# Up-projection as seven products of quarter blocks, in three passes of 704 rows

## The diff under test

A pass has 704 rows, in two halves of 352. The up-projection of two neighbouring column blocks is a 2x2 product of blocks (D in two halves of four chunks, rows in two halves), made by Winograd's form of Strassen's method: seven products of 12 matmuls of 128x352 each per pair of blocks, over four sums of weight quarters (`combine`, on POOL) and four sums of row quarters (once per pass, on DVE). The seven slots of weights are single and serve the gate half (h = 0) and the value half (h = 1) in turn. ACT makes the high parts, POOL the sums and the low parts. Products that several outputs share are accumulated in one PSUM bank and copied out on the way (`take`), then added to another bank (`join`).

```diff
-HALF = ROWS // 2
-NS, SUB = 3, HALF // 3
+PASSES = 3
+R = ROWS // PASSES
+SUB = R // 2
+NP = 7
+HK = KC // 2
+def combine(pool, slot, raw, up_plain, s2, ready, base):
+    a11, a12, a21, a22 = raw[:, 0:HK, 0:P], raw[:, HK:KC, 0:P], raw[:, 0:HK, P:2 * P], raw[:, HK:KC, P:2 * P]
+    if slot == S1:
+        pool.tensor_tensor(up_plain[:, S1], a21, a22, ALU.add).then_inc(ready, 1)
+    elif slot == S2:
+        pool.wait_ge(ready, base + 1)
+        pool.tensor_tensor(s2[:, :, :], up_plain[:, S1], a11, ALU.subtract).then_inc(ready, 1)
...
 # phase_feed, gpsimd
+            def low(it, h, slot):
+                base = NP * it if h else NP * (it - 1)
+                pool.wait_ge(up_high[h], base + slot + 1)
+                pool.tensor_tensor(up_lo[:, slot], whole(slot, raw_up[:, h], up_plain, s2), up_hi[:, slot].bitcast(F32), ALU.subtract).then_inc(up_ready[h], 1)
             def body(it):
+                if not first(it):
+                    prepare(it, 0, (A11, S1, S2, A12, S3, A22, S4))
+                prepare(it, 1, (A11,))
+                if not first(it):
+                    split_down(it - 1)
+                prepare(it, 1, (S1, S2, A12, S3, A22, S4))
 # phase_feed, tensor
+            def product(it, h, slot):
...
+                if slot in (S2, S3, A22):
+                    pe.wait_ge(taken[h], 4 * it + {S2: 1, S3: 2, A22: 3}[slot])
+                if slot == S4:
+                    pe.wait_ge(joined[h], 3 * it + 2)
+                out = ps_u[:, h, bank, 0:SUB]
+                for k in range(HK):
                     for n, (a, b) in enumerate(((up_hi, nhi), (up_hi, nlo), (up_lo, nhi))):
+                        ins = pe.matmul(out, a[:, slot, k, :], b[:, slot, k, :], start=(begins and k == 0 and n == 0), stop=(k == HK - 1 and n == 2),
+                                        skip_group_check=True)
+            def body(it):
+                for slot in (A11, S1, S2, A12, S3):
+                    product(it, 0, slot)
+                product(it, 1, A11)
+                product(it, 0, A22)
+                product(it, 0, S4)
+                if not first(it):
+                    down(it - 1, range(0, PARTIALS - 1))
+                for slot in (S1, S2, A12, S3):
+                    product(it, 1, slot)
+                if not first(it):
+                    down(it - 1, range(PARTIALS - 1, PARTIALS))
+                product(it, 1, A22)
+                product(it, 1, S4)
 # phase_feed, scalar
             def body(it):
+                if not first(it):
+                    base(it - 1, 1, 0)
+                    high(it, 0, (S4,))
+                take(it, 0, A11)
+                high(it, 1, (A11,))
+                take(it, 0, S2)
+                if not first(it):
+                    round_a(it - 1)
+                take(it, 0, S3)
+                take(it, 1, A11)
+                take(it, 0, A22)
+                base(it, 0, 1)
...
+                take(it, 1, A22)
+                if not last:
+                    high(it + 1, 0, (A22,))
+                base(it, 1, 1)
 # phase_feed, vector
+            def finish(it):
+                history(it, 1)
+                convolve(it, 1, 1, 1)
+                convolve(it, 1, 1, 0)
+                join(it, 1, S4)
+                convolve(it, 1, 0, 1)
+                convolve(it, 1, 0, 0)
+                keep_history(it, 1)
+                multiply(it)
+                low_a(it, 1)
             def body(it):
+                if not first(it):
+                    finish(it - 1)
+                    dve.wait_ge(convolved[1], 2 * it)
+                load_taps(it)
+                join(it, 0, A12)
+                if not first(it):
+                    low_a(it - 1, 0)
+                join(it, 0, S1)
+                history(it, 0)
+                convolve(it, 0, 1, 1)
+                convolve(it, 0, 1, 0)
+                join(it, 0, S4)
+                if not first(it):
+                    add(it - 1, (0, 1))
+                convolve(it, 0, 0, 1)
+                if not first(it):
+                    add(it - 1, (2, 3))
+                convolve(it, 0, 0, 0)
+                keep_history(it, 0)
+                if not first(it):
+                    add(it - 1, range(4, PARTIALS - 1))
+                join(it, 1, A12)
+                join(it, 1, S1)
+                if not first(it):
+                    add(it - 1, range(PARTIALS - 1, PARTIALS))
 # program
-        for ch in range(2):
+        for ch in range(PASSES):
```

More of the change, by code:

```diff
@@ L987, in _ @@
             sp.wait_ge(stored, 16 * len(BLOCKS))
-            load_mixed(sp, t, 0, keep["feed"][0], keep["feed"][2]["mixed"], range(KC - 1, KC))
+            load_mixed(sp, t, 0, keep["feed"][0], keep["feed"][2]["mixed"], LATE_CHUNKS)
         @block.gpsimd
@@ L1398, in _ @@
             divide(BLOCKS[NB], 2)
[L1401 to L1404 removed]
+PASSES = 3
+R = ROWS // PASSES
+SUB = R // 2
+LAST = SEQ - R * (PASSES - 1)
+EDGES = [(a, min(a + P, R)) for a in range(0, R, P)]
+NP = 7
+HK = KC // 2
+NIT = FT // 2
+B11, T1, T2, B21, T3, T4, B22 = range(NP)
+A11, S1, S2, A12, S3, A22, S4 = range(NP)
 def first(i):
@@ L1423, in iterations, with ends_apart, is_last @@
         steps.done = start + (count - (peel - 1)) * per
+def ends_apart(eng, body, count, peel=1):
+    for i in range(peel):
+        body(i)
+    with eng.Fori(peel, count - 1) as i:
+        body(i)
+    body(count - 1)
+def is_last(i, count):
+    return isinstance(i, int) and i == count - 1
 def row_tiles(ch, starts):
     tiles = []
-    cuts = sorted(set(starts) | ({PROMPT_1} if ch else set()) | {HALF})
+    last = ch == PASSES - 1
+    cuts = sorted(set(starts) | ({LAST} if last else set()) | {R})
     for lo, hi in zip(cuts[:-1], cuts[1:]):
@@ L1433, in row_tiles, with quarter @@
             w = min(P, hi - a)
-            sample = ch == 1 and a >= PROMPT_1
-            tiles.append((a, w, "sample" if sample else "prompt", a - PROMPT_1 if sample else HALF * ch + a))
-    return tiles
-def phase_mix(nc, t, ch, ident, ones, hT, nhi, nlo, raw_up, up_hi, up_lo, diag, begun):
+            sample = last and a >= LAST
+            tiles.append((a, w, "sample" if sample else "prompt", a - LAST if sample else R * ch + a))
+    return tiles
+def quarter(raw, slot):
+    rows = slice(HK, KC) if slot in (A12, A22) else slice(0, HK)
+    cols = slice(P, 2 * P) if slot == A22 else slice(0, P)
+    return raw[:, rows, cols]
@@ L1501, in _ @@
             iterations(pool, body, KC // 2, steps=st, peel=2)
[L1502 to L1508, removed]
+            raw = raw_up[:, 0]
+            pool.wait_ge(up_loaded[0], 16)
+            for slot in (A11, S1, S2, A12, S3, A22, S4):
+                if slot == A12:
+                    pool.wait_ge(product[0], KC // 2)
+                if slot == A22:
+                    pool.wait_ge(product[1], KC // 2)
+                if slot == S1:
+                    combine(pool, S1, raw, up_plain, s2, up_combined, 0)
+                    combine(pool, S2, raw, up_plain, s2, up_combined, 0)
+                    pool.wait_ge(up_combined, 2)
+                elif slot in (S3, S4):
+                    combine(pool, slot, raw, up_plain, s2, up_combined, 0)
+                    pool.wait_ge(up_combined, COMBINED[slot])
+                src = whole(slot, raw, up_plain, s2)
+                pool.tensor_tensor(up_hi[:, slot], src, ones[:, 0:1].unsqueeze(1).broadcast_to([P, HK, P]), ALU.mult).then_inc(up_high, 1)
+                pool.wait_ge(up_high, slot + 1)
+                pool.tensor_tensor(up_lo[:, slot], src, up_hi[:, slot].bitcast(F32), ALU.subtract).then_inc(up_ready, 1)
+            pool.wait_ge(up_ready, NP)
+            pool.wait_ge(up_loaded[1], 16)
         @block.tensor
@@ L1618, in phase_feed @@
[L1618 to L1622, removed]
+        with ExitStack() as place:
+            work = Pool_(nc, place, f"ffn{ch}").sb("work", [P, KC, R])
@@ new lines, in phase_feed @@
+        gv = m.sb("gv", [P, 2, 2, R])
+        a_hi, a_lo = m.sb("a_hi", [P, 2, R], F32R), m.sb("a_lo", [P, 2, R], F32R)
+        up = m.sb("up", [P, 2, R + 4])
+        sums = m.sb("sums", [P, 3, SUB])
+        p1, u2, u3 = (sums[:, n, :] for n in range(3))
+        taps = m.sb("taps", [P, 8, 2])
+        idle = m.sb("idle", [P, 2])
+        ps_u, ps_d = m.ps("ps_u", [P, 2, 3, 512]), m.ps("ps_d", [P, 2, 512])
+        two = lambda name: [m.sem(f"{name}{u}") for u in range(2)]
+        raw_loaded, combined, up_high, up_ready = two("raw_loaded"), two("combined"), two("up_high"), two("up_ready")
@@ L1629, in phase_feed, with pieces @@
-        out_tiles = row_tiles(ch, [0])
+        y_turned, y_kept, stored = m.sem("y_turned"), m.sem("y_kept"), two("stored")
+        y_rows = work[:, :, :].rearrange("p c n -> p (c n)")
+        BANK_A, BANK_C, BANK_E = range(3)
+        PARTIALS = KC * 2
+        last_pass = ch == PASSES - 1
+        runs = [(0, LAST, 2), (LAST, R, 4)] if last_pass else [(0, R, 2)]
```

(191 more changed lines are left out.)

283 lines of the change are left out of this document (137 added, 146 removed).

## The program it belongs to

```python
def out_and_ffn(x, a_pool, a_attn, a_mem, conv_hist, lw):
    h = x + jnp.concatenate([a_pool, a_attn, a_mem], axis=-1) @ lw['w_out']
    n = rms_norm(h, lw['norm2'])
    up = n @ lw['w_up']                                # (rows, 1024) @ (1024, 5632)
    T = up.shape[1]
    ext = jnp.concatenate([conv_hist, up], axis=1)     # causal convolution over rows, width 3
    c = lw['conv_b']
    for j in range(CONV_W):
        c = c + ext[:, j:j + T] * lw['conv_w'][j]
    g, val = jnp.split(c, 2, axis=-1)
    y = h + (jax.nn.silu(g) * val) @ lw['w_down']
    return y, ext[:, -(CONV_W - 1):]
```

## The kernel as it stood

| what | value |
|---|---|
| time, median of 3 runs | 3262.91 us (3257.75 to 3263.11) |
| profiled execution: its span | 3261.1 us |
| mean granted TensorE clock | 0.958 of full speed |
| PE matmul busy | 2991.8 us (92%), 18794 matmuls |
| DVE busy | 2006.0 us (62%) |
| POOL busy | 1275.2 us (39%) |
| ACT busy | 1161.8 us (36%) |
| first and last matmul of the up-projection start at | 1495.9 and 3200.2 us |

### One profiled run, no edit

How to read it: one execution, slowest core, us unless ns; L and a number is a source line. 1 busy time by engine, 2 the same in 40 slices (tenths; PEclk the granted TensorE clock), 3 DMA queues, 4 the chain that set the end, 5 groups by cost and what they waited for, 6 DMA issues and landing times. The chain is left out here.

```text
span 3261.1 us, 49598 instructions
## 1 busy us (share of the span) xinstructions
PE 2991.8 (92%) x18794; PEld 2820.1 (86%) x18794; DVE 2006.0 (62%) x3899; ACT 1161.8 (36%) x2031; POOL 1275.2 (39%) x590
## 2 busy tenths in 40 slices
PE   7999995788899799898999999998888999999997
PEld 5888874677888689797999999998788999999996
DVE  5665663787777877405655666655127667666664
ACT  4333334776878676412221112221212211222112
POOL 0000003788899771245433343332145334433320
PEclk7999996999999899898999999999989999999998
DMA  4222225321211010321111111101331111111101
GB/s 170 89 86 86 86 97 154 87 62 38 56 38 49 11 49 16 107 85 56 62 39 39 39 49 53 51 26 53 113 98 39 39 39 44 59 51 39 39 13 55
DMA packets 166245, 200.47 MB, mean 61 GB/s; under 512 B 27967, under 2 KB 140900, under 8 KB 164068
## 3 DMA queue, kind: packets, MB, share of 16 engines
q1 hardware_dynamic: 165076, 198.81, 19.0%
q10 hardware_dynamic: 1040, 0.00, 0.0%
HBM read 153.53 MB, written 45.25 MB: 61 GB/s over the span
## 5 line engine op out<-in xcount | busy, mean ns | idle before, releaser
L1002 POOL TENSOR_TENSOR keep_long<-keep_long,keep_w 128x1024 f32<-128x1024 f32 (+10 forms) x160 | 268.5, 1689 | 631.1 <-ACT keep_long L1162 629.2
L1831 DVE SCALAR_TENSOR_TENSOR ffn_gv<-ffn_up,ffn_taps,ffn_gv 128x1056 f32<-128x1056 f32 (+2 forms) x264 | 415.1, 1586 | 157.4 <-ACT ffn_gv L1784 151.1
L1852 DVE TENSOR_TENSOR feed_hT<-feed_hT,ffn_ps_d 128x352 f32<-128x352 f32 x528 | 275.1, 521 | 329.1 <-PE ffn_ps_d L1737 329.1
L1724 PE MATMUL ffn_ps_u<-feed_nhi,feed_up_hi 128*128 128x352 f32 x2112 | 460.1, 326 | 15.5 <-DVE feed_nlo L1862 11.0
L1724 PE MATMUL ffn_ps_u<-feed_nhi,feed_up_lo 128*128 128x352 f32 x2112 | 456.6, 324 | 0.0
L1724 PE MATMUL ffn_ps_u<-feed_nlo,feed_up_hi 128*128 128x352 f32 x2112 | 456.4, 324 | 0.0
L1724 PEld LDWEIGHTS ffn_ps_u<-feed_nhi,feed_up_hi 128*128 128x128 f32 x2112 | 360.9, 190 | 19.0 <-DVE feed_nlo L1862 12.4
L1737 PE MATMUL ffn_ps_d<-ffn_a_hi,ffn_down_hi 128*128 128x352 f32 x1056 | 343.5, 325 | 23.7 <-DVE ffn_a_lo L1843 18.4
L1724 PEld LDWEIGHTS ffn_ps_u<-feed_nhi,feed_up_lo 128*128 128x128 f32 x2112 | 364.0, 188 | 0.0
L1724 PEld LDWEIGHTS ffn_ps_u<-feed_nlo,feed_up_hi 128*128 128x128 f32 x2112 | 360.2, 188 | 0.0
L1670 POOL TENSOR_TENSOR feed_up_hi<-feed_raw_up,feed_ones 128x1024 fp32r<-128x1024 f32 x82 | 171.3, 2089 | 471.6 <-PE ffn_ps_u L1724 447.7
(11 more groups left out here) (253 smaller groups left out, 5961.9 us busy)
## 6 DMA issues: line engine op xcount, KB each, us to landing
feed_raw_up<-in_w_up SPq DMA_DIRECT2D x44, 1024.0 KB, 4.9
scratch_sT<-keep_long SPq DMA_DIRECT2D x16, 1472.0 KB, 5.1
ffn_raw_down<-in_w_down SPq DMA_DIRECT2D x22, 1024.0 KB, 4.8
feed_nlo<-scratch_mixT SPq DMA_DIRECT2D x16, 528.0 KB, 6.4
keep_short<-in_x_prompt SPq DMA_DIRECT2D x16, 512.0 KB, 4.7
att_qa<-scratch_sT SPq DMA_DIRECT2D x16, 512.0 KB, 5.0
att_qb<-scratch_sT SPq DMA_DIRECT2D x32, 256.0 KB, 5.6
feed_raw_up<-in_w_out SPq DMA_DIRECT2D x16, 512.0 KB, 3.8
```

Of the source, the lines that this page charges most:

```text
L1002: ins = pool.tensor_tensor(at[:, h:h + 2], at[:, h:h + 2], weights, ALU.mult)
L1724: ins = pe.matmul(ps_u[:, half, s, 0:SUB], a[:, q, k, :], b[:, k, SUB * s:SUB * s + SUB], start=(k == 0 and n == 0), stop=(k == KC - 1 and ...
L1831: ins = dve.scalar_tensor_tensor(gv[:, half, lo:hi], up[:, lo + shift + j - 2:hi + shift + j - 2], taps[:, 2 * j + half, e:e + 1], gv[:, h ...
L1852: dve.tensor_tensor(at, at, ps_d[:, j % 2, 0:SUB], ALU.add).then_inc(partial_read[j % 2], 1)
```

## Expected

TensorE was taken as the limit in the feeds, the other engines waiting for it. The sum was 3263 - 127 (matmuls) + 65 (one more pass end) + 110 (stalls) = about 3310 us, 8 times in 10 between 3205 and 3410 us.

## On the chip

The kernel now needs 14.3% more time.

The kernel with the change takes 3726.64 us (median of 4 runs, 3722.14 to 3728.43) against 3261.03 us before: the ratio is 1.1425, 95% interval 1.1408 to 1.1441, or 466 us more. The forecast was 3310 us, within 3205 and 3410.

The account below looks back on a forecast made before the run.

Parts of the forecast that it names:

- The matmuls: Up-projection on TensorE: 6336 matmuls fall to 5544, at 0.16 us each 127 us off the path.
- That DVE's convolutions wait for POOL: Loop: a pair of convolutions takes 2.67 us alone, 7.08 us when POOL starts a 4.59 us instruction with it.
- the stalls of TensorE: Loop iterations: waits put at 3 to 4 us per iteration, 110 us over 33 iterations.
- the chain over ACT and DVE: From the last pass through bank A to the next iteration's third product: 8 to 9 us, where three products cover 6.
- The third pass: Passes: what is added first is one more end of a pass, within the estimated 65 us.
- The end of one more pass, with the row sums: Between feeds: TensorE idle 19 and 13 us, clock 9 us more, plus smaller gaps and row sums; 65 us estimated.
- The way to the other side: Loop: DVE finds gaps between POOL's short instructions, stalls near 1 us per iteration, time near 3235 us; faster by over 0.2%: 0.35.

## Afterwards

### Why the prediction was right in direction and far too small

The main cause: DVE's instructions whose operands all lie in SBUF wait for POOL's instructions to end, and the change gives POOL more weight work for fewer rows. With POOL's work cut to a few columns from the third iteration of each feed on, and the work of the other engines kept, the kernel fell from 3726.6 to 3398.4 us, its iteration from 54.8 to 44.3 us and DVE's time per iteration from 37.5 to 22.1 us for the same instructions. That is 328 of the 466 us; the larger part of what is left lies in the starts and drains of the passes, where POOL kept its full width.

- *The matmuls, forecast at 127 us less: right.* There are 792 fewer, and an iteration without gaps would be 264 at 0.161 us, 42.5 us; the forecast had 43.
- *That DVE's convolutions wait for POOL: the right mechanism, and the step that failed on its size.* I put the stalls of TensorE, from DVE behind POOL and from the chain over ACT and DVE together, at 3 to 4 us per iteration, 110 us in all. They are 12.3 us in the first two passes and 18.3 us in the last; over nine steady iterations per pass that makes some 386 us (18 x 12.3 + 9 x 18.3). The chain is the small part: with POOL narrow 1.8 us are left. On DVE behind POOL three things were left out. The wait also holds for the multiplication of gate and value and for the low part of the activations, 5.09 us for a pair of multiplications and up to 5.28 us for a low part in place of 1.8 and 0.88 us, since POOL's split of the down weights (9.4 us) falls just there. DVE works in order, so the joins that release TensorE stand behind them. And TensorE pays twice: behind its gaps, one of them some 5.5 us long in each iteration of the first two passes, its matmuls start 0.29 us apart for a while, at the lower clock, which costs some 4 us per iteration (busy 46.8 us for 42.5 us of work).
- *The third pass, priced at one more end of a pass: wrong.* What a shorter pass does to the loop by itself was not priced apart from the seven products. With three passes and the old eight products the kernel took 3534.7 us, 274 us more than before. POOL splits a weight block for 27 us per iteration whatever the rows are; in passes of 1056 rows it hid under 69.6 us of matmuls, in passes of 704 rows it has 46.4 us, and iterations took 52 to 58 us. With POOL cut to a few columns in that kernel, they took 46.4 us and the whole kernel 3302.6 us. So of the 466 us the seven products stand for the other 192 us only.
- *The end of one more pass, with the row sums, forecast at 65 us: too small.* The kernel took 466 us more than before; what is left of that beside the saved matmuls and the steady loops is 466 + 127 - 386, about 207 us. The start and end of a pass as such are 43 us of it (three passes and eight products with POOL cut, against two passes). The rest comes with the seven products: their drain waits 18.9 us for the last low part of the activations, against 9.3 us with eight products, the row sums keep TensorE waiting for 6.9 and 14.0 us, and the first iteration of a feed takes 60 to 65 us. DVE waits for POOL there too: in the drain two pairs of convolutions take 7.75 and 3.97 us in place of 1.94 us, and one row sum takes 4.48 us beside a POOL instruction where another of its size takes 1.63 us. No run narrowed POOL in these stretches, so how much of this rest is the same wait stays open.
- *The way to the other side, that DVE finds gaps between POOL's short instructions: it does not.* A pair of convolutions takes 2.8 to 3.5 us there, and 1.94 us when POOL is narrow.

With POOL narrow in the steady iterations the seven products still lose: 3398.4 us against 3302.6 us for eight products in three passes, one run each. The steady iteration gains 2.1 us (44.3 against 46.4 us), in the last pass 0.4 us (46.0 against 46.4 us), and that does not pay for their starts and drains. As POOL kept its full width in those, the two runs do not show what the seven products would cost without POOL's work there.

The Trainium skill's page "SBUF — State Buffer", section "SBUF: two separate sides", says that DVE and GpSimd share a port pair as an exclusive lock, held for a whole instruction, and that a DVE instruction with two inputs in SBUF takes part in it against a GpSimd instruction that reads SBUF. The traces agree: the low part of the activations took 0.88 to 5.28 us, while the adds of `down`, with one operand in PSUM, took 0.50 to 0.52 us in all 528 records, also where a POOL instruction ran beside them.

What also stays open is how the last pass divides its 18.3 us between cut instructions and waits: with POOL narrow it is still 1.7 us slower per iteration than the others, and no run took the cut alone.

### What to carry to other kernels

Before rows are traded for passes, list the work that is done per pass and not per row; if POOL does it while DVE works on operands in SBUF, the two wait for each other, and it is not enough that TensorE's time per iteration exceeds the time of each alone: with three passes and eight products, POOL was busy for 28 us of an iteration and DVE, without waits for POOL, for 21 us, and yet the iteration took 52 to 58 us in place of 46.4 us of matmuls. Read a DVE instruction's time against the shortest record of its form: in this kernel what was longer was a wait that the page counts as busy and no list of waits names. Fewer matmuls are worth their price only if the gaps that they open stay small: here the gaps took some 8 us of an iteration, and matmuls at the lower clock behind them some 4 us more.

### What the runs showed of the hardware

- The wait behind POOL does not shrink with the width of the waiting instruction: 16 columns took 3.82 us behind a 4.60 us instruction, and 0.16 us without; a copy of two columns took 3.30 us and ended with a POOL instruction of 3.60 us.
- Waiting goes both ways and is counted as busy on both sides: POOL's low part of a slot took 1.29 us alone and 1.92 us beside DVE's instructions, and POOL's split of the down weights 4.32 and 5.11 us in place of 3.60 and 4.59 us.
- Behind a gap of 5.49 us in a busy loop the granted clock was at its lower level: 13 matmuls in a row started 0.29 us apart, and then 0.16 us again.
